# A two-block transformer kernel: a rearranged opening, a wide form for one projection, and a spread recurrence

## The edit

The opening: slot 0 is loaded in two halves and each half split on its own; x is scaled by rate and gain in one VectorE operation; there are 8 + 7 filler calls in place of 24; TensorE takes both token halves of slot 0 before slot 1; the rotary angles are worked out in seven pieces inside the first feed-forward. The mixer: ya takes the wide form, its gelu runs one step later; the four recurrences stand at steps 15, 16, 18 and 20 in place of 15 to 18; the copy of the first half of v moves from v0's last step to the second gate slot. At the boundary before the second block the second half of one remainder moves behind the scales.

```diff
-GATE0, REC0 = 5, 15
+GATE0, REC = 5, {15: 0, 16: 1, 18: 2, 20: 3}
-WIDE = ("sc", "sh", "sb")
+WIDE = ("ya", "sc", "sh", "sb")
...
             for i, n in enumerate(ORDER):
                 src = SOURCE[n]
+                if i == 0:
+                    for part, loaded in ((0, first_half_loaded), (1, raw_loaded[0])):
+                        sp.dma_start(raw[0][:, 1024 * part:1024 * part + 1024].rearrange("p (k n) -> p k n", n=SLOTC),
+                                     src[:, 4 * part:4 * part + 4, :]).then_inc(loaded, 16)
+                    continue
...
+            def gelu(l, j):
+
+                pair = slice(2 * j, 2 * j + 2)
+                act.wait_ge(col_summed.sem, col_summed.at(l, col_index("ya", j) + 1))
+                A(tiles(a2)[:, pair, :], tiles(a2)[:, pair, :], ACT.Gelu_apprx_tanh).then_inc(gelu_ready.sem, 1)
...
+                        if (name, j) in (("ga", 1), ("v1", 3)):
+                            i = int(name == "v1")
+                            act.wait_ge(slot_used, l * SLOTS + AT["v0" if i == 0 else "v1"] + 4)
+                            act.wait_ge(oa_ready.sem, oa_ready.at(l, 4))
+                            A(v_rows[0][:, D * i:D * i + D], ps[:, 4:6, :].rearrange("p a n -> p (a n)"),
+                              ACT.Copy).then_inc(v_ready0.sem, 1)
...
                         elif name == "ya":
-                            A(tiles(a2)[:, pair, :], pv, ACT.Gelu_apprx_tanh).then_inc(gelu_ready.sem, 1)
+                            A(tiles(a2)[:, pair, :], col_halves(j)[1], ACT.Copy).then_inc(col_low.sem, 1)
+                            if j >= 1:
+                                gelu(l, j - 1)
+                        elif (name, j) == ("v0", 0):
+                            gelu(l, 3)
...
-            head(0)
+            act.wait_ge(first_half_loaded, 16)
+            head(0, 0)
             u_heads(0, 0)
+            act.wait_ge(raw_loaded[0], 16)
+            head(0, 1)
+            u_heads(0, 1)
             head(1)
-            u_heads(0, 1)
+            head(2)
             head_copy(0, 0)
-            head(2)
             head(3)
+            head_copy(0, 1)
             head(4)
-            head_copy(0, 1)
...
+            def first_scales(tt):
+
+                dve.wait_ge(x_loaded[tt], 16)
+                dve.wait_ge(pre_scale.sem, pre_scale.at(0, tt + 1))
+                for q in (2 * tt, 2 * tt + 1):
+                    V.scalar_tensor_tensor(rescaled[:, tt, halves(q)], x[:, tt, halves(q)], pre_rs[:, tt:tt + 1],
+                                           pre_gain[:, halves(q)], ALU.mult, ALU.mult).then_inc(pre_scaled.sem, 1)
...
-                rest(n + 2, 1)
+                if g in THREE_HEADS:
+                    rest(n + 2, 1)
                 pre_scales(g, 1)
+                if g not in THREE_HEADS:
+                    rest(n + 2, 1)
...
+                    if which == 0 and l == 0 and 1 <= p <= 7:
+                        angle_part(p - 1)
...
-                            part = tiles(a1)[:, pair, :] if name == "sc" else col_sum(j)
+                            part = tiles({"ya": a2, "sc": a1}[name])[:, pair, :] if name in ("ya", "sc") else col_sum(j)
...
-                        if REC0 <= m < REC0 + 4:
-                            if m == REC0:
+                        if m in REC:
+                            if REC[m] == 0:
                                 dve.wait_ge(decays_ready.sem, decays_ready.at(l, 1))
                                 dve.wait_ge(roots_ready.sem, roots_ready.at(l, 1))
-                            recurrence(l, m - REC0)
+                            recurrence(l, REC[m])
...
-            for tt in range(TT):
-                dve.wait_ge(x_loaded[tt], 16)
-                pre_gains(0, tt)
-                pre_scales(0, tt)
-            rest(0)
+            dve.sem_inc(pre_gained.sem, 4)
+            first_scales(0)
+            rest(0, 0)
             u_rests(0, 0)
+            rest(0, 1)
+            first_scales(1)
+            u_rests(0, 1)
             rest(1)
-            u_rests(0, 1)
...
+                if g == 0:
+                    turn(0, 0)
+                    keep_warm(7)
+                    head_slot(0, 0, 0, turn_at=7)
+                    head_slot(0, 0, 1).then_inc(slot_used, 1)
+                    head_slot(0, 1, 0).then_inc(head_mm.sem, 2)
+                    head_slot(0, 1, 1).then_inc(slot_used, 1)
+                    return
...
-            keep_warm(24)
+            keep_warm(8)
```

More of the change, by code:

```diff
@@ L318, in build @@
         slot_used = sem("slot_used")
+        first_half_loaded = sem("first_half_loaded")
         x_loaded = [sem(f"x_loaded{i}") for i in range(TT)]
@@ L682, in head @@
                 i = POS[n]
-                if only != 1:
+                if only != 1 and n > 0:
                     act.wait_ge(raw_loaded[i % RAW], 16 * (i // RAW + 1))
@@ L901, in mixer @@
                                 A(columns_of(a5, j // 2, tt), half_bank(j // 2, tt), ACT.Sigmoid).then_inc(ga_ready.sem, 1)
[L902 to L906, removed]
                         elif name == "g" and j % 2 == 1:
@@ L1230, in gate_sum, with angle_part @@
                     dve.sem_inc(gate_summed.sem, 1)
+            TWO_PI = 2 * np.pi
+            C1 = 6.28125
+            C2 = float(np.float32(np.round((TWO_PI - C1) * 2 ** 21) / 2 ** 21))
+            C3 = float(np.float32(TWO_PI - C1 - C2))
+            MAGIC = 1.5 * 2 ** 23
+            PI_IN = float(np.nextafter(np.float32(np.pi), np.float32(0)))
+            ang, spins = a1[:, 0:S], a1[:, S:2 * S]
+            def angle_part(i):
+                if i == 0:
+                    dve.wait_ge(pos_loaded, 32)
+                    own.done(V.tensor_copy(ang, a0[:, 0:S].bitcast(I32)))
+                    own.done(V.tensor_scalar(ang, ang, inv_freq[:, 0:1], None, ALU.mult))
+                    return
+                r, shift = (i - 1) // 3, (0.0, 0.25)[(i - 1) // 3]
+                arg = angle[:, r, :]
+                if (i - 1) % 3 == 0:
+                    own.done(V.tensor_scalar(spins, ang, 1.0 / TWO_PI, shift, ALU.mult, ALU.add))
+                    own.done(V.tensor_scalar(spins, spins, MAGIC, None, ALU.add))
+                    own.done(V.tensor_scalar(spins, spins, MAGIC, None, ALU.subtract))
+                elif (i - 1) % 3 == 1:
+                    own.done(V.scalar_tensor_tensor(arg, spins, -C1, ang, ALU.mult, ALU.add))
+                    own.done(V.scalar_tensor_tensor(arg, spins, -C2, arg, ALU.mult, ALU.add))
+                else:
+                    own.done(V.scalar_tensor_tensor(arg, spins, -C3, arg, ALU.mult, ALU.add))
+                    if shift:
+                        own.done(V.tensor_scalar(arg, arg, float(np.pi / 2), None, ALU.add))
+                    own.done(V.tensor_scalar(arg, arg, PI_IN, -PI_IN, ALU.min, ALU.max))
+                if i == 6:
+                    dve.sem_inc(angles, 1)
             def feed_forward(l, which, base):
@@ L1374, in mixer @@
                                 V.tensor_tensor(acc, half_bank(j // 2, tt), acc, ALU.mult).then_inc(acc_ready.sem, 1)
-                        elif name in V_HALF and j == 3:
-                            dve.wait_ge(slot_used, n + 1)
-                            V.tensor_copy(v_rows[1][:, D * V_HALF[name]:D * V_HALF[name] + D],
+                        elif (name, j) in (("ga", 1), ("v1", 3)):
+                            i = int(name == "v1")
+                            dve.wait_ge(slot_used, l * SLOTS + AT["v0" if i == 0 else "v1"] + 4)
+                            V.tensor_copy(v_rows[1][:, D * i:D * i + D],
                                           ps[:, 6:8, :].rearrange("p a n -> p (a n)")).then_inc(v_ready1.sem, 1)
@@ L1413, in mixer @@
                         early(n)
[L1417 to L1422, removed]
             V.memset(ones, 1.0).then_inc(ones_ready, 1)
@@ L1440, in _ @@
             rest(4)
[L1441 to L1456, removed]
             for l in range(DEPTH):
@@ L1889, in turn_head @@
                 ins.then_inc(ret_turned.sem, 1)
-            EMPTIED = {"xa": xa_ready, "q": q_ready, "k": k_ready, "ya": gelu_ready, "ga": ga_ready, "lru_out": acc_ready,
+            EMPTIED = {"xa": xa_ready, "q": q_ready, "k": k_ready, "ga": ga_ready, "lru_out": acc_ready,
                        "gb": gb_ready, "ret_out": ret_added, "gc": gc_ready}
@@ L1983, in mixer @@
                                 pe.wait_ge(g_ready.sem, g_ready.at(l, 2 * j + 6))
-                            elif name == "sb":
-                                pe.wait_ge(ret_added.sem, ret_added.at(l, 2 * j + 2))
+                            elif name in WIDE:
+                                before = EMPTIED[BEFORE[name]]
+                                pe.wait_ge(before.sem, before.at(l, 2 * j + 2))
                             elif name == "q" and j == 3:
```

## What the kernel has to compute

```python
def hybrid_mixer(u, positions, w_in, ...):
    proj = u @ w_in
    xa, ya, q, k, v, g, sb, sc, sh, gates = jnp.split(proj, cuts, axis=-1)
    xa = causal_depthwise_conv(xa, lru_conv_w) + lru_conv_b
    ha = rg_lru(xa, ...)          # h = a * h_before + sqrt(1 - a*a) * (i * x)
    oa = (ha * jax.nn.gelu(ya)) @ w_lru_out
    ret = retention(q, k, v, positions)   # rotary angles come from positions
    ob = (jax.nn.silu(g) * ret) @ w_ret_out
    oc = (sb * causal_depthwise_conv(sc * sh, sc_conv_w)) @ w_sc_out
    ga, gb, gc = jnp.split(jax.nn.sigmoid(gates), 3, axis=-1)
    return (ga * oa + gb * ob + gc * oc) @ w_out

def rmsnorm(x, g):
    return x * lax.rsqrt(jnp.mean(x * x, axis=-1, keepdims=True) + EPS) * g

def swiglu(u, w_in, w_out):
    gate, up = jnp.split(u @ w_in, 2, axis=-1)
    return (jax.nn.silu(gate) * up) @ w_out
```

## The kernel as it stood

| | us |
|---|---|
| median of 3 runs (2012.83 to 2014.20) | 2013.88 |
| profiled execution, own time | 2013.98 |
| its span in the profile | 2012.1 |
| TensorE busy | 1989.9 (99%) |
| VectorE busy | 1323.9 (66%) |
| ScalarE busy | 987.4 (49%) |

### Its profile

One profiled execution on the slowest core, in us unless ns is written; L12 is line 12 of the kernel. 1 busy time (PEld: TensorE's weight loads), 2 busy tenths in 40 slices (PEclk: granted clock), 3 DMA queues, 4 the chain that ended last, 5 costly groups with the idle time before them and its releaser, 6 DMA issues.

```text
span 2012.1 us, 26965 instructions
## 1 busy us (share of the span) xinstructions
PE 1989.9 (99%) x11072; PEld 1720.9 (86%) x11072; DVE 1323.9 (66%) x1628; ACT 987.4 (49%) x1373; POOL 110.6 (5%) x211
## 2 busy tenths in 40 slices
PE   9999999999999999999999999999999999999997
PEld 8888998878888988888899987888888888988886
DVE  7656777547676665766669655576666666677665
ACT  5445465344444544544545644444444444654344
POOL 1003000000000000100310000000010101110001
PEclk9999999999999999999999999999999999999999
DMA  7665355544665556465654464456645664455552
GB/s 255 202 212 199 127 187 197 194 133 162 203 221 188 166 190 209 163 200 192 221 178 158 156 211 165 148 189 210 219 159 184 233 228 134 126 159 182 187 192 101
DMA packets 245081, 369.25 MB, mean 184 GB/s; under 512 B 6615, under 2 KB 179959, under 8 KB 244958
## 3 DMA queue, kind: packets, MB, share of 16 engines
q1 hardware_dynamic: 239936, 352.34, 52.6%
q0 software_dynamic: 4528, 14.85, 2.3%
q10 hardware_dynamic: 494, 0.32, 0.1%
HBM read 366.28 MB, written 1.08 MB: 183 GB/s over the span
## 4 chain that ended last, share of the span: by engine, by line
PE 94%; DVE 3%; ACT 1%; issue 1%; POOL 0%; DMA 0%; DVEq 0%; POOLq 0%; ACTq 0%
PE ps L1663 21%; PE ps L1682 20%; PE ps L1910 19%; PE ps L1664 11%; PE ps L1769 6%; PE ps L1652 2%; PE ps L1653 2%; PE ps L1651 2%; PE ps L1731 2%; DVE w_lo L1093 1%; PE ps L1751 1%; PE ps L1851 1%; PE ps L1707 1%; DVE a L1277 1%; PE ps L2079 1%
## 5 line engine op out<-in xcount | busy, mean ns | idle before, releaser
L1093 DVE TENSOR_TENSOR w_lo<-raw,w_hi 128x1024 fp32r<-128x1024 f32 x638 | 752.0, 1221 | 345.2 <-ACT w_hi L690 343.4
L690 ACT ACTIVATE w_hi<-raw 128x1024 fp32r<-128x1024 f32 x638 | 639.3, 1052 | 301.2 <-PE ps L1682 178.6
L1663 PE MATMUL ps<-u,w_hi 128*128 128x512 f32 x1840 | 650.3, 398 | 0.0
L1664 PE MATMUL ps<-u,w_lo 128*128 128x256 f32 x1840 | 516.5, 281 | 0.0
L1663 PEld LDWEIGHTS ps<-u,w_hi 128*128 128x128 f32 x1840 | 345.5, 188 | 84.8 <-issue 0.8
L1664 PEld LDWEIGHTS ps<-u,w_lo 128*128 128x128 f32 x1840 | 347.6, 189 | 0.4
L1910 PE MATMUL ps<-w_hi,u 128*128 128x512 f32 x640 | 205.5, 396 | 2.0 <-DVE w_lo L1093 2.0
L1910 PEld LDWEIGHTS ps<-w_hi,u 128*128 128x128 f32 x640 | 120.2, 188 | 29.5 <-DVE w_lo L1093 2.8
L1682 PE MATMUL ps<-w_hi,h_hi 128*128 128x512 f32 x448 | 138.4, 390 | 0.0
L1682 PE MATMUL ps<-w_lo,h_hi 128*128 128x512 f32 x448 | 138.0, 389 | 0.0
L1682 PE MATMUL ps<-w_hi,h_lo 128*128 128x512 f32 x448 | 137.9, 389 | 0.0
(11 more groups left out here) (303 smaller groups left out, 2682.0 us busy)
## 6 DMA issues: line engine op xcount, KB each, us to landing
raw<-in_w_mix_in_dram SPq DMA_DIRECT2D x112, 1024.0 KB, 5.1
raw<-in_ffn_w_in_dram SPq DMA_DIRECT2D x88, 1024.0 KB, 5.1
raw<-in_ffn_w_out_dram SPq DMA_DIRECT2D x44, 1024.0 KB, 4.9
raw<-in_w_ret_out_dram SPq DMA_DIRECT2D x16, 1024.0 KB, 5.1
raw<-in_w_up_dram SPq DMA_DIRECT2D x16, 1024.0 KB, 5.6
raw<-in_w_down_dram SPq DMA_DIRECT2D x16, 1024.0 KB, 4.8
raw<-in_w_in_dram SPq DMA_DIRECT2D x9, 1024.0 KB, 5.3
raw<-in_w_lru_out_dram SPq DMA_DIRECT2D x8, 1024.0 KB, 5.1
```

Of the source, the lines that this page charges most:

```text
L690: A(parts(n)[0][:, part], raw[i % RAW][:, part], ACT.Copy).then_inc(heads_done, 1)
L1093: V.tensor_tensor(parts(n)[1][:, part], raw[i % RAW][:, part], parts(n)[0][:, part], ALU.subtract)\
L1663: M(ps[:, bank0 + a, :], hi[:, k, c], u[:, :, k, :], start=k == 0, stop=False)
L1664: ins = M(ps[:, bank0 + a, 0:S], lo[:, k, c], u_hi[:, k, :], start=False, stop=k == KD - 1)
```

## A guess before measuring

TensorE, busy for 99% of the span, was taken as the bound. Gains of 3.5 + 2.1 + 0.8 + 0.4 = 6.8 us make 2013.9 into 2007.1 us, 8 times in 10 between 2004.0 and 2010.3 us.

## Timing with the edit

New time over old: 0.9956, so close to no change.

| | before | after |
|---|---|---|
| median, us | 2013.85 | 2004.94 |
| runs | 5 (2012.83 to 2014.20) | 5 (2003.80 to 2005.27) |
| span of the profiled execution, us | 2012.1 | 2003.1 |

The ratio after to before is 0.9956, 95% interval 0.9944 to 0.9969: faster, by 8.9 us in the medians and 9.0 us in the spans.

A forecast was written before the change was run, and what follows sets the result against it.

The forecast's parts named there:

- The opening, 3.5 us: Kernel start: less filler, slot 0 in halves, one VectorE pass; first projection matmul at 12.5 to 13 us, 3.5 us gained.
- The angle arithmetic, 0 us: Angles moved into the feed-forward: frees VectorE where TensorE did not wait for it, so 0 us.
- The recurrences, 2.1 us: Mixer, both layers: spreading recurrences over steps 15 to 20, with v copied later, keeps VectorE's lag under the lookahead; 2.1 us back.
- The wide form, 0.8 us: Mixer's ya: a wide step takes 0.354 us against 0.36 in columns; over 16 steps, 4 slots, 2 layers 0.8 us.
- The remainder, 0.4 us: Last mid-kernel boundary: moving the remainder behind the scales brings about 0.4 us.
- The way to slower: Mixer: later gelu and four more ScalarE copies per layer delay head copies; TensorE starves, near 2018 us; slower 0.03.

## Afterwards

### Why the prediction was right, and where it missed

The kernel gained 8.9 us (2013.85 to 2004.94); the forecast was 6.8, with the direction right and the time inside the range of 2004.0 to 2010.3 us, 0.9 from its lower end. Three of its four terms were clearly too small (0.8, 2.1 and 0.4 us, where the traces show 1.69, 2.63 and 1.04), so the sum was short by about a quarter of the gain. The main cause of the gain is the shorter opening, 3.63 us: the first wide slot starts at 25.88 us in place of 29.51. The spread recurrences come next with 2.63 us, then the wide form of ya with 1.69 and the moved remainder with 1.04.

**The opening, 3.5 us: right in size, incomplete in its reason.** The forecast said that the filler, and not the data, set the start, and gave 12.5 to 13 us for the first projection matmul; it came at 12.33. But in the kernel before, cutting the filler from 24 to 8 calls and nothing else gained nothing (2013.41 against 2013.27 us), and the new order with all 24 calls left in put the first wide slot only 0.48 us earlier, in an execution whose filler happened to be 1.2 us shorter. With the filler cut alone, TensorE idled for 4.34 us until the split and the rest of u were there, and then worked for 4.4 us at a granted clock of 0.50. With filler put into that idle time the clock stayed at 1.00 in the same stretch, 39 matmuls fitted where there had been 20, and the first wide slot came at 27.88 us, 1.63 earlier than before; the other 2.00 us came only with the split in halves, the single scale pass and the new order, which were not run apart. So the filler did two things, and the forecast saw one: it held the start, and it kept the clock. In the changed kernel u is ready soon enough for the first projection matmul to start at 12.33 us, and 7 filler calls behind the transposes leave TensorE no idle time before it, so that the cut pays. The page "TensorE: Matmul & The Clock Gate" of the Trainium skill, Part 1, has the clock at one of two levels, the lower one for an array that has been idle. The trace agrees: 0.50 behind the idle stretch, and 1.00 where filler stood in it.

That 3.5 us came so close is in part luck. The forecast did not count with the clock, and the 7 calls that guard it were in the change but not in its reasoning; a kernel without them was not run. And 0.44 of the measured 3.63 us is a first load that happened to land earlier (2.15 us for 2.59).

**The angle arithmetic, 0 us: right for the kernel before, not for the changed one.** The forecast gave nothing for moving it, as TensorE did not wait for it. In the kernel before that is so. Once the opening is shorter it is not: with 8 filler calls ahead of the transposes and 16 behind, and the angles still in one block of 6.4 us on VectorE, TensorE waited 0.77 us in the first feed-forward, and about 1.0 of the 1.63 us won at the first wide slot was gone by the end of that row of slots. In the kernel with all of the change that wait is not there. So the pieces win nothing by themselves and seem to keep what the opening wins; the changed kernel with the angles in one block was not run, so this is argued and not shown.

**The recurrences, 2.1 us: mechanism right, size 2.63.** The forecast said that four recurrences in consecutive steps made TensorE wait at the second gate slot, and took the wait that the profile shows (about 1 us a layer). The stretch from v0 to v1 shrank by 1.30 us: the row counts 0.99 us, but from the matmul ahead of the wait to the one behind it is 1.38 us (333.26 to 334.64), where this slot's pace is 0.23, so 1.15 us is lost there, and the next matmul is 0.10 us late too. More was at stake than that wait: with the wide ya and the recurrences still in four steps in a row, the kernel took 2010.27 us, 5.3 above the changed one (timed in another job), with two waits and 2.87 us more in each layer. ya in wide form makes TensorE arrive 0.85 us sooner and gives VectorE one more sum of 0.68 us right before the first recurrence.

**The wide form, 0.8 us: a mis-sized term, 1.69.** The forecast said that a step of two wide matmuls is issued faster than one of three short ones, and took 0.354 us for the wide step from a slot of the first feed-forward, against 0.36 in columns. The column step was right: ya's four column slots took 23.22 us, which is 64 steps of 0.360 and 0.18 us for slow first matmuls. The wide step was not. Two wide matmuls 16 steps apart in ya after:
```profile
285.07 0.39 PE L1707 MATMUL ps<-u,w_hi 128*128 128x512 f32 x1
...
290.62 0.39 PE L1707 MATMUL ps<-u,w_hi 128*128 128x512 f32 x1
```
And two 16 steps apart in the sc and sh slots of the kernel before:
```profile
470.02 0.39 PE L1663 MATMUL ps<-u,w_hi 128*128 128x512 f32 x1
...
475.57 0.39 PE L1663 MATMUL ps<-u,w_hi 128*128 128x512 f32 x1
```
Both pairs are 5.55 us apart, 0.347 a step, and 64 such steps with the same 0.18 us make the 22.37 us of ya after. So 0.006 us a step became 0.013. A difference of two nearly equal numbers has to be read as near as possible to the stage that changes; here the sc and sh slots of the same mixer had the pace before the change. With ya alone back in columns the stage took 23.22 us again.

**The remainder, 0.4 us: a mis-sized term, 1.04.** The forecast gave 0.4 us without a working. The longest wait of the transposes fell from 1.90 to 0.85 us, and nothing of that was taken back: the projection slots behind it took as long as before (8.0 us). With the remainder put back alone the wait was 1.90 us again; the time of that kernel, 2004.86 us, can't confirm it, as runs of one kernel differ by more than the effect.

The way to slower, that splits would come late at the last v slot, did not come about: with the recurrences spread no gate slot and no v slot waits.

### What to carry to other kernels

Filler ahead of the first matmul can do two things, and here did both: it keeps the clock, and it holds the start. Before cutting it, look at what TensorE will do in the time set free: if it will be idle, the clock may fall and take the gain, as it did here behind 4.3 us, so shorten the chain of the other engines in the same change and leave filler in the gap that stays. When TensorE is made to arrive sooner, look for the next block on another engine that was just early enough (here the angles, and four recurrences in a row), since it becomes the new wait. Price a small difference between two forms in the stage that changes or next to it: another stage with the same instructions can have another pace.

### What the runs showed of the hardware that was not expected

- In the kernel before with the filler cut alone, the granted clock fell to 0.50 behind 4.3 us of idle time and was 0.50 over the 4.4 us from 14.60 to 19.00 us. Behind 1.9 us of idle time it fell to 0.50 in one execution (the kernel with the remainder put back) and stayed at 1.00 in another (the kernel before).
- Wide slots of the same instructions have two paces at a granted clock of 1.00: 0.354 us a step in the feed-forwards and in the mixer's sb slots, and 0.347 in ya, sc and sh, in the kernel before and after alike where both have them. In one execution the first feed-forward ran at the faster one (72.20 in place of 73.57 us for 13 slots). Nothing here tells why.
- The filler of the opening is slow at first, although the windows from 2 to 8 us show a granted clock of 1.00: in the changed kernel 16 matmuls take 3.78 us, and some microseconds later 14 take 1.73. How long the slow part lasts differs between executions: 48 of them took 8.24 us in the kernel before and 7.04 in the changed kernel with 24 calls.
